# The halo's two rows copied behind the sample rows, so that the convolution's products of 128 and of 2 columns become one of 130

## The edit

`xnT` gets two more columns per contraction chunk and begins 64 bytes earlier, so that it still ends where it did. VectorE copies columns 126 and 127, the last halo rows, behind the sample columns once, in the head of the kernel. Slot 0 of each block then has three groups in place of five: C and h with 130 columns, B with 128. ScalarE's copy of C out of PSUM takes 130 columns, and VectorE multiplies the halo's two values from it, which leaves the copy `chal` and its semaphore wait out.

```diff
-        xnT = at(KB(0), [KC, EXT], BF16)
+        xnT = at(KB(0) - 64, [KC, EXT + 2], BF16)
...
-        chal = at(L2 + 4864, [2], F32)
...
                     bk = main_bank()
-                    group(bk[:, 384:386], c_pairs(c, 1, 126, 2))
-                    group(bk[:, 386:388], c_pairs(c, 2, 126, 2))
-                    group(bk[:, 0:128], c_pairs(c, 1, 1152, 128))
-                    group(bk[:, 128:256], c_pairs(c, 2, 1152, 128))
-                    group(bk[:, 256:384], c_pairs(c, 0, 1152, 128)).then_inc(p_cb, 1)
+                    if c == 0:
+                        e.wait_ge(v_hal, 1)
+                    group(bk[:, 0:130], c_pairs(c, 1, 1152, 130))
+                    group(bk[:, 130:260], c_pairs(c, 2, 1152, 130))
+                    group(bk[:, 260:388], c_pairs(c, 0, 1152, 128)).then_inc(p_cb, 1)
...
-                        e.activation(out=csb[n % 2][:, 0:128], in_=cv_bank(c, 0)[:, 0:128], func=AF.Identity).then_inc(a_cc, 1)
+                        e.activation(out=csb[n % 2][:, 0:130], in_=cv_bank(c, 0)[:, 0:130], func=AF.Identity).then_inc(a_cc, 1)
...
+            e.wait_ge(n_ev0, 10)
+            e.wait_ge(n_ev1, 10)
+            e.tensor_copy(out=xnT[:, :, EXT:EXT + 2], in_=xnT[:, :, 126:128]).then_inc(v_hal, 1)
             e.wait_ge(p_st, 1)
...
                     e.wait_ge(a_cc, n + 1)
-                    e.tensor_copy(out=chal, in_=bk[:, 384:386]).then_inc(v_hal, 1)
-                    e.tensor_copy(out=us[:, :, 0:2], in_=scT[:, c, :].rearrange("p (s j) -> p s j", j=2)).then_inc(v_hal, 1)
-                    e.tensor_tensor(out=us[:, :, 2:10], in0=v3(csb[n % 2][:, 0:128]), in1=v3(bk[:, 128:256]), op=ALU.mult).then_inc(v_u, 1)
-                    e.wait_ge(v_hal, 2 * c + 1)
+                    e.tensor_copy(out=us[:, :, 0:2], in_=scT[:, c, :].rearrange("p (s j) -> p s j", j=2))
+                    e.tensor_tensor(out=us[:, :, 2:10], in0=v3(csb[n % 2][:, 0:128]), in1=v3(bk[:, 130:258]), op=ALU.mult).then_inc(v_u, 1)
...
-                    e.tensor_tensor(out=ubuf[:, 0:2], in0=chal, in1=bk[:, 386:388], op=ALU.mult)
+                    e.tensor_tensor(out=ubuf[:, 0:2], in0=csb[n % 2][:, 128:130], in1=bk[:, 258:260], op=ALU.mult)
...
-                    e.tensor_tensor(out=aT[:, c, TP:TR], in0=t1b[n % 2][:, 0:128], in1=bk[:, 256:384], op=ALU.mult).then_inc(v_a, 1)
+                    e.tensor_tensor(out=aT[:, c, TP:TR], in0=t1b[n % 2][:, 0:128], in1=bk[:, 260:388], op=ALU.mult).then_inc(v_a, 1)
```

## What the kernel has to compute

```python
xn = rms_norm(x, g_mix)
z = xn @ w_in                       # [B | C | h | q | k | v | gate_conv | gate_attn]
u = c_gate * h_conv                 # D_CONV = 1024 channels
full = concatenate([prev, u], axis=1)
conv_out = w[0] * full[:, 0:t] + w[1] * full[:, 1:1 + t] + w[2] * full[:, 2:2 + t]
y_conv = (b_gate * conv_out) @ w_conv_out
```

## Baseline

| | before |
|---|---|
| time, median of 3 runs | 1962.41 us (1961.78 to 1962.81) |
| the profiled execution, its own time | 1960.3 us |
| its span on the slowest core, core 4 | 1958.8 us |
| spans of the 8 cores | 1948.7 to 1958.8 us |
| granted TensorE clock of the cores, mean | 0.996 to 0.999 |
| TensorE busy | 1917.4 us (98%) |
| VectorE busy | 735.5 us (38%) |
| ScalarE busy | 372.3 us (19%) |
| TensorE's share of the chain that ended last | 94% |

### One profiled run, no edit

One profiled execution on the slowest core, in us unless ns is written; L12 is line 12 of the kernel. 1 busy time (PEld: TensorE's weight loads), 2 busy tenths in 40 slices (PEclk: granted clock), 3 DMA queues, 4 the chain that ended last, 5 costly groups with the idle time before them and its releaser, 6 DMA issues.

```text
span 1958.8 us, 31599 instructions; the slowest of 8 cores (1948.7 to 1958.8 us)
## 1 busy us (share of the span) xinstructions
PE 1917.4 (98%) x12330; PEld 1009.6 (52%) x12528; DVE 735.5 (38%) x1423; ACT 372.3 (19%) x871; POOL 175.6 (9%) x201
## 2 busy tenths in 40 slices
PE   7899999999999999999999999999999999999998
PEld 6655565555555555445554545454545454544443
DVE  4446788622222222135105151515151424233236
ACT  3455455411111111123100000010000000000023
POOL 1221320100000010000010000000000000001000
PEclk9999999999999999999999999999999999999999
DMA  7994534555555584927184454535353544636224
GB/s 177 186 157 51 74 43 65 65 69 65 65 65 65 65 108 65 264 38 98 32 125 70 65 73 57 87 43 86 44 86 47 83 64 66 81 50 88 49 64 166
DMA packets 210171, 162.17 MB, mean 83 GB/s; under 512 B 15525, under 2 KB 194407, under 8 KB 206249
## 3 DMA queue, kind: packets, MB, share of 16 engines
q0 software_dynamic: 200448, 123.74, 47.0%
q1 hardware_dynamic: 9578, 36.39, 6.0%
HBM read 273.75 MB, written 14.03 MB: 147 GB/s over the span
## 4 chain that ended last, share of the span: by engine, by line
PE 94%; DMA 4%; issue 1%; ACT 1%; DVE 0%; DVEq 0%; SPq 0%; ACTq 0%; POOL 0%; POOLq 0%
PE psum L561 79%; PE psum L658 11%; DMA arena<-w_o 2%; DMA arena<-w_in 2%; DMA arena<-x_ext 1%; PE psum L743 1%; PE psum L732 1%; PE psum L715 1%; PE psum L870 0%; PE psum L631 0%; ACT arena L1031 0%; DVE arena L1499 0%; ACT arena L943 0%; PE psum L787 0%; PE psum L769 0%
## 5 line engine op out<-in xcount | busy, mean ns | idle before, releaser
L561 PE MATMUL psum<-arena 128*128 128x512 bf16 (+3 forms) x9584 | 1601.5, 327 | 18.0 <-ACT arena L949 6.7
L561 PEld LDWEIGHTS psum<-arena 128*128 128x128 bf16 x9744 | 823.6, 98 | 789.7 <-issue 12.4
L1464 DVE TENSOR_TENSOR arena<-arena,psum 128x512 bf16<-128x512 f32 (+1 forms) x132 | 73.2, 555 | 601.9 <-PE psum L561 601.9
L1474 DVE TENSOR_TENSOR arena<-arena,psum 128x512 f32<-128x512 f32 x360 | 246.4, 688 | 74.8 <-PE psum L561 73.9
L1108 ACT ACTIVATE arena<-psum 128x512 f32<-128x512 f32 (+1 forms) x132 | 64.9, 491 | 885.6 <-PE psum L561 885.6
L658 PE MATMUL psum<-arena 128*128 128x512 bf16 x986 | 230.2, 379 | 2.1 <-issue 0.2
L658 PEld LDWEIGHTS psum<-arena 128*128 128x128 bf16 x1024 | 95.8, 98 | 97.3
L1398 DVE TENSOR_TENSOR arena<-arena,psum 128x512 f32<-128x512 f32 (+1 forms) x48 | 26.6, 554 | 251.9 <-PE psum L561 251.9
L1076 ACT ACTIVATE arena<-psum 128x512 f32<-128x512 f32 (+1 forms) x96 | 47.2, 491 | 322.0 <-PE psum L561 321.3
L452 POOL DMA_DIRECT2D arena<-w_g x22 | 25.2, 1148 | 705.3 <-PE psum L561 705.3
L452 POOL DMA_DIRECT2D arena<-w_in x38 | 39.5, 1045 | 523.7 <-PE psum L561 333.6
(11 more groups left out here) (141 smaller groups left out, 720.1 us busy)
## 6 DMA issues: line engine op xcount, KB each, us to landing
arena<-w_in POOLq DMA_DIRECT2D x22, 1024.0 KB, 15.5
arena<-w_g POOLq DMA_DIRECT2D x22, 1024.0 KB, 10.2
arena<-w_u POOLq DMA_DIRECT2D x22, 1024.0 KB, 14.5
arena<-w_d POOLq DMA_DIRECT2D x22, 1024.0 KB, 8.0
arena<-x_ext SPq DMA_DIRECT2D x19, 1024.0 KB, 14.5
arena<-w_in POOLq DMA_DIRECT2D x16, 768.0 KB, 10.6
arena<-w_o POOLq DMA_DIRECT2D x8, 1024.0 KB, 31.4
y<-arena SPq DMA_DIRECT2D x8, 1024.0 KB, 3.9
```

The lines of the kernel that those rows point to most:

```text
L561: ins = e.matmul(out, lhsT=l, rhs=r, start=(k == 0), stop=(k == last))
L1464: e.tensor_tensor(out=guT[j % 2][:, mi, r0:r0 + w], in0=sgl[it % NSG][:, 0:w], in1=bank((gate_bank[it] + 1) % 8)[:, 0:w], op=ALU.mult).the ...
L1474: e.tensor_tensor(out=hs, in0=hs, in1=bank(down_bank[g]), op=ALU.add).then_inc(v_dn, 1)
```

## Timing with the edit

About level: a run takes 0.27% less time than it did.

The changed kernel takes 1956.99 us, the median of 8 runs, against 1962.2 us for 8 runs of the kernel before. The ratio is 0.9973, with a 95% interval of 0.9963 to 0.9982: faster by 0.27%, or 5.3 us by the ratio, with 3.5 to 7.3 us in the interval. In some executions of any kernel here a die of four cores is granted a lower clock, as in the one of 2088.7 us among these eight, and all ratios, and all medians and counts of runs from here on, leave such executions out. The profiled execution has a span of 1955.6 us on its slowest core, which is now core 7, and 1952.1 us on core 4.

A forecast was written before the change was run, and what follows sets the result against it. The prediction took TensorE to set the pace from 170 to 700 us. Removing small products (6.7 us), less added columns (0.2 us) and waits (about 0.5 us), gave 1962.4 - 6 = 1956.4 us, range 1952.8 to 1960.2 us.

The forecast's parts named there:

- TensorE sets the pace where the change acts: From 170 to 400 us TensorE is busy 227.40 of 230 us, so time saved in its stream should reach the end.
- The price of the small products: In the convolution slots, 32 two-column matmuls per block at 26 ns each, 0.84 us a slot, 6.7 us over eight blocks.
- The 7.5 us from the form's busy time: Alternative price of the 256 two-column matmuls in the convolution slots, read from their busy time alone: 7.5 us.
- The two added columns: In the convolution slots, two more columns on 256 products at 0.43 ns a column add 0.2 us.
- VectorE off the path: VectorE loses eight halo copies and gains one small copy in the head; neither was held to lie on the path.
- The half microsecond set aside for TensorE's waits on ScalarE: In the attention and convolution stage, shorter slots give the softmax less time to finish behind them, losing about 0.5 us.
- The way to the other side: Shifted input rows cost some 3,300 matmuls 5 ns more each, about 1972 us; held unlikely, slower by over 0.2% given 0.05.
- The product of 510 columns: Evidence against dearer shifted reads: this product starts one element off and still runs at full rate, 0.22 us.
- The sum, 6.7 - 0.2 - 0.5 = 6 us: Whole-kernel saving: small products removed, less added columns and longer waits for ScalarE, 6 us off 1962.4 us.

## Review

### Why the prediction was right

**The main cause.** The kernel became faster because 256 matmuls of two columns left TensorE's stream, in a stage that TensorE paces. Each cost 25 ns, since a slot of 80 matmuls took 3.48 us with its 32 small ones and 2.68 us without them. With these products left out of the old kernel, and VectorE as busy as before on other columns, the stage of attention and convolution (from the first to the last product of 512 columns for the queries and the convolution) went from between 313.3 and 313.6 us to between 306.7 and 307.1 us. With the same products put back into the changed kernel it went from between 307.3 and 307.6 us to between 313.8 and 314.8 us, and the two runs that there are, 1964.0 and 1965.3 us, lay where the kernel before lies on that chip (median 1964.0 us).

**TensorE sets the pace where the change acts: right.** It was busy 227.40 of 230 us there, and eight slots (the products of a block's sample rows and halo) that were shorter by 6.16 us in all shortened the stage by 6.0 us on the core where both were read.

**The price of the small products, put at 6.7 us from the slot's remainder of 26 ns each: right, a little high.** The slot without them took 2.68 us, not the 2.64 us that came from products of 55 ns, so the small ones measured 0.80 us a slot, 6.4 us in all. The 7.5 us from the form's busy time was the worse reading. A group's busy time holds the tail of its last matmul as well, while the distance from start to start does not.

**The two added columns, put at 0.2 us: right.** The slot of the changed kernel took 2.71 us against 2.68 us without any halo products, 0.03 us a slot, 0.24 us in all.

**VectorE off the path: right.** With its eight copies and their waits put back into the changed kernel, the stage stayed at 307.2 to 307.6 us. The new copy in the head took 0.20 us once and appears in no wait of TensorE.

**The half microsecond set aside for TensorE's waits on ScalarE, because shorter slots would hide less of the softmax: wrong, though small.** The five waits did go from 1.9 to 2.1 us in all, on every core that was read. But they were 2.1 us as well in the old kernel with the new layout alone, whose slots are as long as ever, and 1.9 us in the old kernel without the small products, whose slots are the shortest. The 0.2 us came with the layout or its copy in the head; through what, no run shows.

**The way to the other side, that rows of 2564 bytes in place of 2560 make each of some 3,300 matmuls 5 ns dearer, to about 1972 us: did not happen.** (By its own figures it ends at 1972.9 us, 16.5 us above the forecast.) The stretch of gates, merge and first output products took 409.10 us in both kernels, and the old kernel with the new layout alone kept its slot of 3.48 us and its 409.10 us. The product of 510 columns, which starts one element off and ran at its full rate, had pointed the right way.

**The sum, 6.7 - 0.2 - 0.5 = 6 us, against 5.3 us measured by the ratio.** The interval of the ratio reaches from 3.5 to 7.3 us, so the two don't differ. Up to the end of the stage the sum is met to within 0.1 us, and that is partly luck: the small products were priced 0.3 us too high (6.7 us for 6.4) and the loss in the waits as well (0.5 us for 0.2), and the two errors cancel.

In the profiled executions a part was lost in the wait for the output projection's weights. From the end of the stage to the first transpose of the next norm, the slowest core took 463.9 us before and 466.8 us after: it waited 4.6 us for these weights in place of 2.9 us, and took 51.3 us in place of 50.2 us for what follows, with its clock at 0.50 for about 7 us in place of about 3. The runs give no sign that the change causes this. On the mean of the eight cores the same stretch took 461.6 us before and 462.6 us after, 463.0 us with the layout alone, 462.9 us with the small products left out, 462.8 us with them put back in the changed kernel and 463.1 us with VectorE's copy put back. The kernels with and without the small products lie mixed, in one profile of each, so why it varies is open.

### What to carry to other kernels

Where TensorE paces a stage, a tiny product costs what its start-to-start distance says, not what its columns say: append its columns to a neighbour that uses the same weights, and only the columns are paid. Price it from the slot in the timeline, the distance from one start to the next, and compare a small change by the length of the stage between two fixed instructions on every core. Here that resolved 0.3 us, while the spans of one execution's cores varied by 10 to 13 us.

### What the runs showed of the hardware

A matmul with its own weight load did not get cheaper below a certain width. Two columns cost 25 ns by the slot with and without them. Products of 32 columns follow each other at the same distance, as core 4 of the kernel before shows:

```profile
301.23 0.18 PE L769 MATMUL psum<-arena 128*128 128x32 bf16 x1
301.25 0.18 PE L770 MATMUL psum<-arena 128*128 128x32 bf16 x1
301.28 0.18 PE L769 MATMUL psum<-arena 128*128 128x32 bf16 x1
```

From 301.23 to 301.28 us there are two of them, 25 ns each, while products of about 130 columns cost about 56 ns (2.71 us for 48, of which 32 have 130 columns and 16 have 128) and 510 columns 0.22 us. The Trainium skill states the same in "TensorE: Matmul & The Clock Gate", section "Wait — 56ns, not 53.3ns?": the distance from start to start does not fall below about 25 ns, however few the columns. These traces agree, with 25 ns at 2 and at 32 columns. The same page's "Back-to-back issue gap" gives about 81 ns for 128 columns in a stream where each matmul has its weight load. Here it was 2.68 us for 48, 56 ns, and the measurement decides. That the floor belongs to the matmul and not to its weight load was not tried.

A wait of TensorE can cost more than its own length. Core 7 of the changed kernel waited 4.64 us for weights, its granted clock stood at 0.50 from 816 to 822 us, and the 224 matmuls behind the wait took 51.29 us; at 1.00 the same matmuls took 48.51 us, after a wait of 2.71 us. The length of the wait alone does not decide it. In the old kernel without the small products, core 2 waited 2.31 us for the same weights and then took 50.19 us with its clock down to 0.50, while core 3 waited 3.13 us, kept 1.00 and took 48.51 us.
